# A fused RWKV-7 / RG-LRU decoder step with 32 experts: router and row gather from x1 before its norm, residual and output bias added in the middle of the experts

**Trace summary.** How to read it: one execution, slowest core, us unless ns; L and a number is a source line. 1 busy time by engine, 2 the same in 40 slices (tenths; PEclk the granted TensorE clock), 3 DMA queues, 4 the chain that set the end, 5 groups by cost and what they waited for, 6 DMA issues and landing times.

```text
span 1277.2 us, 15620 instructions
## 1 busy us (share of the span) xinstructions
PE 1195.5 (94%) x6237; PEld 534.8 (42%) x6238; DVE 437.5 (34%) x849; ACT 214.8 (17%) x416; POOL 72.3 (6%) x89
## 2 busy tenths in 40 slices
PE   5999998997999999999999999999999999999994
PEld 3777697975423333333333333333333333333221
DVE  2338556667223222222222222323222222222225
ACT  3255222212201111111111111111111111111113
POOL 6000018311000000000000000000000000000000
PEclk9999989998889999999999999999999999999998
DMA  9973503048889999999999999999999999999993
GB/s 322 336 263 135 196 1 137 1 170 300 331 341 416 427 428 426 428 428 428 428 427 429 429 428 427 429 429 428 429 427 428 428 430 428 428 427 428 428 427 123
DMA packets 53046, 453.51 MB, mean 355 GB/s; under 512 B 6575, under 2 KB 8323, under 8 KB 27916
## 3 DMA queue, kind: packets, MB, share of 16 engines
q1 hardware_dynamic: 50160, 449.64, 84.8%
q10 hardware_dynamic: 2844, 3.28, 0.8%
HBM read 449.38 MB, written 3.52 MB: 355 GB/s over the span
## 4 chain that ended last, share of the span: by engine, by line
PE 76%; DMA 17%; DVE 4%; ACT 2%; issue 1%; SPq 0%; ACTq 0%; DVEq 0%
PE ps L2081 41%; DMA mem<-in_w_up_dram 16%; PE ps L1620 6%; PE ps L1571 5%; PE ps L2053 4%; PE ps L2134 4%; PE ps L1733 3%; PE ps L2071 2%; PE ps L1591 2%; DVE mem L942 2%; PE ps L1880 1%; ACT mem L862 1%; PE ps L1601 1%; PE ps L1727 1%; PE ps L1630 1%
## 5 line engine op out<-in xcount | busy, mean ns | idle before, releaser
L2081 PE MATMUL ps<-mem 128*64 128x512 f32 x3072 | 685.1, 597 | 11.7 <-DMA mem<-in_w_up_dram 11.2
L2081 PEld LDWEIGHTS ps<-mem 128*64 128x64 f32 x3072 | 211.6, 137 | 455.7 <-issue 417.1
L1452 DVE SCALAR_TENSOR_TENSOR mem<-mem 8x512 f32<-8x512 f32 x64 | 47.5, 741 | 298.3 <-ACT mem L872 297.3
L1571 PE MATMUL ps<-mem 128*128 128x128 f32 (+5 forms) x535 | 89.8, 300 | 25.6 <-ACT mem L862 17.4
L1571 PEld LDWEIGHTS ps<-mem 128*128 128x128 f32 (+5 forms) x535 | 67.2, 176 | 67.6 <-DVE mem L1432 27.0
L1442 DVE SCALAR_TENSOR_TENSOR mem<-ps,mem 128x512 f32<-128x512 f32 x128 | 89.6, 739 | 1.7 <-PE ps L2134 1.7
L1421 DVE TENSOR_SCALAR mem<-ps 128x512 f32<-128x512 f32 x32 | 22.1, 692 | 192.3 <-PE ps L2081 192.3
L1425 DVE TENSOR_SCALAR mem<-ps 128x512 f32<-128x512 f32 x32 | 22.1, 692 | 186.6 <-PE ps L2081 186.6
L1620 PE MATMUL ps<-mem 128*128 128x264 f32 x352 | 81.2, 389 | 0.0
L2134 PE MATMUL ps<-mem 64*128 64x512 f32 x256 | 72.3, 641 | 1.5 <-DMA mem<-in_final_g_dram 1.0
L1620 PEld LDWEIGHTS ps<-mem 128*128 128x128 f32 x352 | 66.1, 190 | 14.4 <-issue 3.4
(11 more groups left out here) (258 smaller groups left out, 729.1 us busy)
## 6 DMA issues: line engine op xcount, KB each, us to landing
mem<-in_w_gate_dram SPq DMA_DIRECT2D x64, 2048.0 KB, 24.9
mem<-in_w_up_dram SPq DMA_DIRECT2D x64, 2048.0 KB, 26.8
mem<-in_w_down_dram SPq DMA_DIRECT2D x64, 2048.0 KB, 28.5
mem<-in_w_ada_dram SPq DMA_DIRECT2D x12, 2048.0 KB, 9.6
mem<-in_w_in_dram SPq DMA_DIRECT2D x5, 2048.0 KB, 11.4
mem<-in_w_out_dram SPq DMA_DIRECT2D x1, 4096.0 KB, 13.1
x_scratch<-mem SPq DMA_DIRECT2D x1, 1056.0 KB, 22.8
mem<-x_scratch SPq DMA_DIRECT2D x1, 1056.0 KB, 24.6
```

The source lines that it names most:

```text
L1452: dve.scalar_tensor_tensor(out=v, in0=o_sb[p0:p0 + NB, :], scalar=gatew[p0:p0 + NB, 2, bass.ds(n, 1)], in1=v, op0=ALU.mult, op1=ALU.add).t ...
L1571: return pe.transpose(dst, src, ident[0:src.shape[0], 0:src.shape[0]])
L2081: mm = pe.matmul(bank_[64 * h:64 * h + 64, :], lhsT[:, s0:s0 + 64], w[:, k, 512 * h:512 * h + 512], start=(not bias and k == 0), stop=(k = ...
```

**Starting point.**

- median of 3 runs: 1272.87 us
- the profiled execution's own time: 1279.05 us
- its span in the profile: 1277.2 us
- TensorE busy: 1195.5 us (94%)
- VectorE busy: 437.5 us (34%)
- ScalarE busy: 214.8 us (17%)
- moved by DMA: 453.51 MB, mean 355 GB/s
- granted TensorE clock, mean: 0.976

**Computes.**

```python
def decoder_layer(x, c, ...):
    mod = (silu(c) @ w_ada + b_ada).reshape(B, 6, D)
    shift1, scale1, gate1, shift2, scale2, gate2 = ...
    h = rmsnorm(x, norm1_g) * (1.0 + scale1) + shift1
    proj = h @ w_in
    ya, new_shift, new_wkv = rwkv7_group(proj[..., :N_COLS_A], ...)
    yb, new_conv, new_lru = rglru_group(proj[..., N_COLS_A:], ...)
    mixed = concatenate([ya, yb]) @ w_out
    x = x + gate1 * mixed                       # x1
    h2 = rmsnorm(x, norm2_g) * (1.0 + scale2) + shift2
    x = x + gate2 * moe_ffn(h2)
    return x, states

def moe_ffn(h):
    logits = h @ router_w + router_b
    top_v, top_i = top_k(logits, 4)
    gates = softmax(top_v)
    # for each of the 32 experts e and the rows routed to it:
    gt = min(xb @ w_gate[e] + b_gate[e], 7)
    up = clip(xb @ w_up[e] + b_up[e], -7, 7)
    out = ((up + 1) * gt * sigmoid(1.702 * gt)) @ w_down[e] + b_down[e]
    # y[row] += gate of the row * out

y_prompt, y_sample = rmsnorm(x, final_g)
```

**Patch.** The gate1 residual and the norm's gain and scale2 are still applied to x1, but the reciprocal root and shift2 are not applied ahead of the router. The logits are made of the gained x1, multiplied per row by the root afterwards, and a precomputed row (shift2 times the router's weights, plus its bias) is added. The row turns are made from the same gained x1; the copy out of PSUM multiplies by the root, and shift2 is added when the gathered rows are copied (this copy moves from ScalarE to VectorE). The copy of the down product (also from ScalarE to VectorE) multiplies by gate2, so that y needs no gate at the end. y is started by the first expert's result instead of the bias products; x1 and the gated output bias are added by TensorE and VectorE during experts 16 (samples), 17 and 18 (prompt rows), with x1 kept in SBUF. x1 no longer goes to DRAM and back; shift2 and gate2 rows go through DRAM once before the experts. The turned rows of the gather use the bank of the gather (2) instead of the one of the turned activations (3). The last expert's second scatter uses banks 0 and 1. At the end only the norm is left, in halves of 512 columns, with its table loaded ahead.

```diff
...
@@ -391,6 +395,13 @@
                .then_inc(sem("ld_wout"), 16)


+            for c in range(2):
+                wait_out(sp_, "adaR", 10 + c)
+            sp_.dma_start(mods_dram[1, :, :], gate2[0:NROW, :]).then_inc(sem("mods_out"), 16)
+            for c in range(2):
+                wait_out(sp_, "s2", c)
+            sp_.dma_start(mods_dram[0, :, :], shiftr[0:NROW, :]).then_inc(sem("mods_out"), 16)
+
             mats = [I["w_gate"], I["w_up"], I["w_down"]]

...
@@ -419,23 +430,12 @@

             wait_full(sp_, "mA", DC - 1)
             sp_.wait_ge(sem("states_out"), 16 * 8)
-            load_both(0, 2, 2)
-
+            load(0, 2, 2, 0, sem("w_loaded2_0"))
             wait_full(sp_, "ss2")
             sp_.dma_start(bgu[0:E, :], I["b_gate"][0]).then_inc(sem("ld_bias"), 16)
             sp_.dma_start(bgu[E:2 * E, :], I["b_up"][0]).then_inc(sem("ld_bias"), 16)
+            load(0, 2, 2, 1, sem("w_loaded2_1"))
             load_both(1, 0, 3)
-
-            sp_.wait_ge(sem("x1_done"), 1)
-            sp_.dma_start(x1_dram, x1T.rearrange("p c t -> p (c t)")).then_inc(sem("x1_out"), 16)
-
-            for c in range(2):
-                wait_out(sp_, "g2", c)
-            sp_.dma_start(gate2_dram, gate2[0:NROW, :]).then_inc(sem("gate2_out"), 16)
-
-            for c in range(2):
-                wait_full(sp_, "h2", 2, c)
-            sp_.dma_start(bd[0:E, :], I["b_down"][0]).then_inc(sem("ld_bdown"), 16)

...
@@ -449,18 +449,15 @@
             expert_loads(1, 1, first=1)
             expert_loads(2, 2)
             expert_loads(3, 3)
+            for h in range(2):
+                rows_, cs = slice(E * h, E * h + E), slice(512 * h, 512 * h + 512)
+                sp_.dma_start(bd[rows_, :], I["b_down"][0, :, cs]).then_inc(sem("ld_bdown"), 16)
+                sp_.dma_start(bdp[rows_, :], mods_dram[1, 0:1, cs].broadcast_to([E, 512])).then_inc(sem("ld_bdown"), 16)
             with sp_.Fori(1, E // 4) as i:
                 for r in range(4):
                     expert_loads(4 * i + r, r)

             sp_.wait_ge(sem("down_done"), E - 1)
-            sp_.wait_ge(sem("x1_out"), 16)
-            sp_.wait_ge(sem("gate2_out"), 16)
-            sp_.dma_start(x1o.rearrange("p c t -> p (c t)"), x1_dram).then_inc(sem("ld_end"), 16)
-            sp_.dma_start(g2b[:, :], gate2_dram[0:1, :].broadcast_to([P, D])).then_inc(sem("ld_gate2"), 16)
-            for h in range(2):
...
@@ -582,6 +578,19 @@
                 step(pool.tensor_tensor(sqsum[:, :], sqsum[:, :] if c > 1 else sq2[:, 0, :], sq2[:, c, :], ALU.add),
                      "squares_summed")

+            pool.wait_ge(sem("ld_bdown"), 64)
+            step(pool.tensor_tensor(bdp[0:2 * E, :], bdp[0:2 * E, :], bd[0:2 * E, :], ALU.mult), "bias_gated")
+
+            pool.wait_ge(sem("samples_squared"), 2)
+            for a, b in ((0, 64), (64, 0)):
+                step(pool.tensor_copy(ssx[a:a + NB, :], sss[b:b + NB, :]))
+            for a in (0, 64):
+                step(pool.tensor_tensor(sss[a:a + NB, :], sss[a:a + NB, :], ssx[a:a + NB, :], ALU.add), "samples_summed")
+            pool.wait_ge(sem("ld_end"), 16)
+            for h in range(2):
+                r = slice(64 * h, 64 * h + NB)
+                step(pool.tensor_tensor(gts[r, :], y_s[r, :], fing[r, 512 * h:512 * h + 512], ALU.mult), "samples_gained")
+

         @block.scalar
         def _(act):
...
@@ -812,44 +828,55 @@
             root(2)
             act.wait_ge(sem("sample_state"), 1)
...
+            wait_full(act, "c9")
+            out(act.activation(c9[0:NROW, :], bank("c9")[0:NROW, 0:E], ACT.Copy), "c9")
+            act.wait_ge(sem("mods_out"), 32)
             wait_full(act, "wkv")
             out(act.activation(wkvo[0:HN, :, :].rearrange("p q n -> p (q n)"), bank("wkv")[0:HN, :], ACT.Copy),
                 "wkv")
             wait_out(act, "wkv")
             state(O["wkv_prompt"].rearrange("a b h i j -> i (a b h) j"),
                   wkvo[0:HN, :, :].rearrange("p q (t j) -> p (q t) j", t=2))
-            wait_full(act, "ss2")
-            out(act.activation(rs2[:, :], bank("ss2")[:, 0:NT], ACT.Sqrt, bias=eps1, scale=1.0 / D), "ss2")
             for c in range(DC):
-                act.wait_ge(sem("h2_scaled"), c + 1)
-                mark(act.activation(h2T[:, c, 0:T], h2T[:, c, 0:T], ACT.Identity, bias=mod(3, c, slice(0, 1))),
-                     "h2_done")
+                act.wait_ge(sem("mA_added"), c + 1)
+                mark(act.activation(sq2[:, c, :], x1T[:, c, :], ACT.Square), "sq2_done")
+                if c == 1:
+                    wait_full(act, "cB")
+                    out(act.activation(lgB[:, 0, :], bank("cB")[:, 0:E], ACT.Copy), "cB")
+                    out(act.activation(lgB[0:NB, 1, :], bank("cB")[0:NB, E:2 * E], ACT.Copy), "cB")
+                    act.wait_ge(sem("states_out"), 16 * 8)
+                    wait_out(act, "SU", NCH - 1)
+                    act.wait_ge(sem("state_done"), NCH)
+                    for h in range(2):
+                        cs = slice(512 * h, 512 * h + 512)
+                        act.dma_start(mods[64 * h + NB:64 * h + 64, :, :],
+                                      mods_dram[:, 0:1, cs].rearrange("k r n -> r k n")
+                                      .broadcast_to([SLOTS - NB, 2, 512])).then_inc(sem("ld_mods"), 16)
+                        act.dma_start(mods[64 * h:64 * h + NB, :, :],
+                                      mods_dram[:, 1:NROW, cs].rearrange("k r n -> r k n")).then_inc(sem("ld_mods"), 16)
+
             wait_full(act, "lgT")
             out(act.activation(lgs[:, :], bank("lgT")[:, 0:NT], ACT.Copy), "lgT")
+            wait_full(act, "ss2")
+            b = bank("ss2")[:, 0:96].rearrange("p (t e) -> p t e", t=3)
+            out(act.activation(rs2t[:, 0:2].unsqueeze(2), b[:, 0:2, 0:1], ACT.Sqrt, bias=eps1, scale=1.0 / D), "ss2")
+            out(act.activation(rs2t[0:NB, 2:3], b[0:NB, 2, 0:1], ACT.Sqrt, bias=eps1[0:NB, :], scale=1.0 / D), "ss2")
+            act.wait_ge(sem("rs2_inverted"), 1)
             for t in range(3):
                 for c in range(2):
                     n = P if t < 2 else NB
-                    if (t, c) == (0, 0):
-                        act.wait_ge(sem("gates_in"), 1)
-                        mark(act.activation(ex[:, :, :], ex[:, :, :], ACT.Exp), "gates_exp")
                     wait_full(act, "h2", t, c)
-                    out(act.activation(h2tok[0:n, t, 512 * c:512 * c + 512], bank("h2", t, c)[0:n, :], ACT.Copy),
-                        "h2", t, c)
-            for c in range(2):
-                wait_full(act, "g2", c)
-                out(act.activation(gate2[0:NROW, 512 * c:512 * c + 512], bank("g2", c)[0:NROW, :], ACT.Copy),
-                    "g2", c)
-
-
-            def x_copy(n):
-                act.wait_ge(sem("gathered"), n + 1)
-                act.activation(Xg[:, :], ps[2][:, :], ACT.Copy).then_inc(sem("x_copied"), 1)
+                    out(act.activation(h2tok[0:n, t, 512 * c:512 * c + 512], bank("h2", t, c)[0:n, :], ACT.Copy,
+                                       scale=rs2t[0:n, t:t + 1]), "h2", t, c)
+            act.wait_ge(sem("gates_in"), 1)
+            mark(act.activation(ex[:, :, :], ex[:, :, :], ACT.Exp), "gates_exp")
+

             def xt_copy(n):
                 act.wait_ge(sem("x_turned"), n + 1)
                 first = isinstance(n, int) and n == 0
                 routed = lambda v: v.rearrange("p (k s) -> p k s", s=SLOTS)[:, :, 0 if first else NB:]
-                act.activation(routed(XTg), routed(ps[3][:, :]), ACT.Copy).then_inc(sem("xt_copied"), 1)
+                act.activation(routed(XTg), routed(ps[2][:, :]), ACT.Copy).then_inc(sem("xt_copied"), 1)

             def sigmoid(n):
                 act.wait_ge(sem("g_read"), n + 1)
@@ -865,24 +892,13 @@
                 act.wait_ge(sem("pt_turned"), n + 1)
                 act.activation(PT[:, :], ps[4][:, 0:T], ACT.Copy).then_inc(sem("pt_copied"), 1)

-            def out_copy(n, over=False):
-                act.wait_ge(sem("down_done"), n + 1)
-                if not over and (not isinstance(n, int) or n > 0):
-                    act.wait_ge(sem("ys_added"), 2 * n)
-                act.activation(o_sb[:, :], ps[5][:, :], ACT.Copy).then_inc(sem("out_copied"), 1)
-
-            def block_step(n, last=False, over=False):
+            def block_step(n, last=False):
                 sigmoid(n)
-                if not last:
-                    x_copy(n + 1)
                 at_copy(n)
                 pt_copy(n)
                 if not last:
                     xt_copy(n + 1)
-                out_copy(n, over)
-
-            act.wait_ge(sem("states_out"), 16 * 8)
-            x_copy(0)
+
             xt_copy(0)
             for r in range(4):
                 block_step(r)
...
-                   .then_inc(sem("x1_copied"), 1)
+            act.activation(small[0:1, 40:41], eps1[0:1, :], ACT.Sqrt)
+            act.wait_ge(sem("ys_added"), 2 * E)
```

(409 more changed lines are left out.)

140 lines of the change are left out of this document (71 added, 69 removed).

**Predicted.** The prediction took the experts' weights' stream to set the end; 14 us from the stream ending sooner plus 11 us after the last down product made 25 us, from 1272.9 to 1248 us, range 1241 to 1257.

**Outcome.** Run time went down by 1.1%.

The changed kernel takes 1260.63 us (median of 18 runs, 1257.63 to 1270.62) against 1276.06 us before (18 runs, 1269.02 to 1288.47): ratio 0.9886, 95% interval 0.9856 to 0.9915, 15.4 us between the medians. The profiled execution took 1260.21 us, its span is 1258.4 us, 18.8 us less than the span shown for before. The forecast was 1248 us: the direction was right, the size was 25 us where about 15 came. Of the 12.6 us between 1248 and 1260.63 us, 3.2 us are the starting point: the forecast went from a median of 3 runs (1272.87 us), and over 18 runs the kernel before takes 1276.06 us.

What follows compares the result with a forecast made beforehand.

Steps and rivals of the forecast that it cites:

- The weights' stream sets the end; TensorE counts only where it frees a slot sooner: Experts: 12.58 MB per expert take 29.4 us at 428 GB/s, TensorE needs about 28.2 us; early DMA idleness is paid.
- Expert 0 starts 10 to 11 us sooner because scaling and shifting leave the router path: Router to expert 0: h2's scaling and shifting and gate2 turns go; 1 to 2 us given back to shift and gate weights.
- The idleness at both places, 12 us, goes: Stream idleness: 6.3 us lost until expert 0's first half, 5.6 us at expert 1 behind bias products; about 12 us gone.
- the 1.08 MB that no longer go to DRAM: DMA traffic: 1.08 MB less to DRAM, counted as 2.5 us towards the stream ending sooner.
- About 1 us of new loads: Weights' stream: the change's new loads cost about 1 us, set against the saved DRAM traffic.
- The stream ends 14 us sooner: Experts: about 12 us less idleness and 2.5 us less traffic, against about 1 us of new loads, give about 14 us.
- 11 us saved at the end: After the last down product: 20.4 us to the last store become 9 to 10 us, 11 us saved.
- a late table load: End: one of the items removed, with x1's copies, two products and sums, to reach 9 to 10 us.
- The base work in experts 16 to 18 is hidden: Experts 16 to 18: base work costs TensorE 2 to 3 us each, hidden behind the weights' stream.
- The copies on VectorE could lengthen each step to 30 us: Experts: copies queue behind VectorE's sums, 2 us waits, 30.2 us per expert, about 1287 us; slower by over 1%: 0.02.

Runs made afterwards that it cites:

- the second trace of before: The kernel before the change, unedited, executed and traced once more: 1279.80 us (one run).

**Why the forecast had the direction right and the size wrong.**

**The main cause of the gain.** The time falls by 15.4 us (1276.06 to 1260.63 us) because the stream of the experts' weights, which but for short losses early on runs at 428 GB/s to the end, gets its first slot back 9.6 us sooner (at 326.31 instead of 335.89 us), loses 2.7 us less behind that point, and because 6.5 us are saved after the last down product (29.7 to 23.2 us from its start to the end). These three are the 18.8 us between the two traced spans. Of the 9.6 us, 5.0 us are won ahead of the router and 4.6 us from there to the free slot. That early idleness is paid in full at the end is shown by a run: six idle products after expert 0, as many as the removed bias products, cost the stream 4.2 us near 360 us, put the last down product 4.0 us later after the first load anew, and took the time from 1260.6 to 1265.9 us. That TensorE's own saving in each expert is worth nothing is shown as well: with the turned rows back in the old bank its step is 28.2 us instead of 27.6, and the time is 1260.85 us. The 5.0 and the 4.6 us and the work taken from the end are read from the traces; no run took those edits back one by one.

**Step by step.**

- *The weights' stream sets the end; TensorE counts only where it frees a slot sooner.* Right, by the two runs just named.
- *Expert 0 starts 10 to 11 us sooner because scaling and shifting leave the router path.* Its first gate product does start 12.2 us sooner (319.99 instead of 332.20 us), but only 7.2 us of that come from the router's path, from the end of x1's products to the gate product, which was 28.0 us and is 20.8: the term is mis-sized, and 5.0 us won further in front hid it. Two waits stand in this path. ScalarE waited for the states' stores and then issued four DMAs amid its squares; it was idle for 7.41 us, GpSimd's sums of squares came at 303.4 us, and TensorE waited 1.66 us for them (read in the trace, not tried by a run). And the first row copy stood behind the gate weights and counts, a 2.36 us pause; with the copy put first, the way from gather to gate product shrank by 1.3 us.
- *Not foreseen: 5.0 us ahead of the router.* x1's products end at 299.20 instead of 304.24 us. The forecast had no term for the front part. The rows of gate2 are now made by two short products instead of eight turned ones, and behind the last modulation weights TensorE's clock no longer falls: the products there take 1.92 us (3.35 before) and the 80 behind them 6.14 (7.71). Two traces of before and the traces of the changed kernel and its variants agree; no run isolated which of the edits does it.
- *The idleness at both places, 12 us, goes.* Half right. At expert 1 it went: 424 to 430 GB/s where a mean of 288 GB/s stood for 20 us before (6.5 us; 5.0 us in the second trace of before). At expert 0 4.8 of 7.2 us stayed. The slot came free 9.6 us sooner, but the filling of the slots also began 5.0 us sooner and had less to move (9.0 MB instead of 9.9 MB from there to the free slot, 2.1 us). So the 1.08 MB that no longer go to DRAM, for which the forecast took 2.5 us more off the end, by this account only made the gap longer that was left ahead of the first free slot. Expert 0 also ran partly at half the clock: 6.3 us from the gate product's start to the free slot, and 3.7 in the trace of before that is shown (5.2 in the second). With full products put into the pause ahead of it the clock stayed at 1.0 and it was 3.69 us: the low clock is worth 2.6 us.
- *About 1 us of new loads.* Too low: the bias and gate2 rows (0.26 MB, 0.6 us) hold the stream at 262 GB/s for 6 us, 2.3 us besides their own bytes, 2.9 us in all. Read in the traces, not tried by a run.
- *The stream ends 14 us sooner.* The last down product starts 12.3 us sooner. The sum came close by luck: the 5.0 us in front, which it did not have, made up for what the router, the clock and the loads did not give.
- *11 us saved at the end.* This is the largest error: 6.5 us. In the forecast's own span, from the copy of the last down product to the last store's issue, 20.4 us became 13.1 and not 9 to 10, and from that issue to the end it is 0.8 us longer (2.95 against 2.16 us). The forecast took off "a late table load" and held the root's table to be loaded ahead. The old load was not on the path: it ran beside VectorE's sums. With these sums gone, ScalarE became the path from 1244.62 to 1253.2 us, and there the table was not ready. It was loaded at 1235.45 us, but behind the branch for overflowing experts ScalarE loaded a table again before the squares and another before the root, 1.28 us each. With ScalarE's branch left out both are gone and the end is 2.15 us shorter (the time is 1258.53 us). The page "ScalarE activation tables: per-element evaluation and per-set limits" of the Trainium skill, section "Table sets in the compiler and the runtime", says that the back end places the loads per block, by the longest run; the traces agree in so far as the loads come and go with the branch, and none shows which block the squares and the root were put in. "ScalarE: Activation LUTs" of the Trainium skill, section "What ACT_TABLE_LOAD costs", gives about 1283 ns for the load, as measured here, and a drain of about 1380 ns besides, which this trace does not show: the load from 1246.10 is followed by the square at 1247.40. The rest of the error is the samples, read in the trace and not tried by a run. Their squares stand ahead of the prompt's, so that even without the load the first prompt square starts 0.8 us after the first of VectorE's four sums is done; and the last store is issued at 1255.45 us, behind the sample rows and their two stores on ScalarE, 0.5 us after the store of the other half.
- *The base work in experts 16 to 18 is hidden.* Right: TensorE 50.0 of 50 us busy from 800 to 850 us, the stream at 428 GB/s.
- *The copies on VectorE could lengthen each step to 30 us.* They did not; with TensorE always at work a step is 27.6 us.

**Left open.** The spans differ by 18.8 us, the medians by 15.4. The kernel before spreads from 1268 to 1289 us over all its runs, and both its traces lie 3 us above its median; no better execution of it was traced. The clock has a part in it: in the five fastest executions of before with a clock on record (1268.07 to 1270.00 us) the mean granted clock is 0.984 to 0.986, in the two traced ones 0.976 and 0.978. So part of the gain that is read from the traces, at the places where the clock was low before, may not be there in every execution. Of the 2.7 us between first load anew and last down product, the rows give 6.5 us (360 to 380 us) and 0.8 us (380 to 400 us) of idleness saved and 2.9 of new loads, so some 1.7 us less than these rows give is not traced.

**What to carry to other kernels.**

Where a stream of loads is the limit, count only what moves its first free slot and its early gaps: 0.6 us more in each of the later steps cost nothing (1260.85 against 1260.63 us), and six small products of 4.8 us in all in the first step, with the slower clock behind them, cost 5.3 us. By the account of the traces, fewer bytes ahead of such a gap are worth nothing as long as a gap is left. When the engine that set the path loses its work, follow the next engine to the end: its waits and table loads, hidden until then, are now paid. Here a table loaded ahead of a branch was loaded again behind it, and leaving out the branch gave 2.15 us; other places for the load or the branch were not tried. When work leaves a critical path, look at what the same edit puts on the engines beside it (here four DMA issues and a wait amid ScalarE's squares, and counts ahead of the first copy), and at TensorE's clock in the products that follow.

**What the runs showed of the hardware that was not expected.**

- The granted clock fell from 1.0 (2.4 GHz) to 0.5 (1.2 GHz) in several settings. In the changed kernel it fell after a pause of 2.36 us in a stage of small products, and stayed there until about 325 us although TensorE was busy without a break from 317.6 us on; with the pause filled by 4.56 us of full products it stayed at 1.0. It also fell there with the pause cut to 0.90 us, and behind a pause of 0.76 us in one of two traces of the kernel before. And it fell with no pause at all, at about 353 us, behind six idle products of 32 rows that began at 348.68 us, as behind the bias products of the kernel before (they began at 357.58 us, and the clock is 0.50 from 360.5 us on). In the front part, pauses of 2.11 and 2.19 us were followed by the low level and pauses of 0.55 to 1.74 us were not.
- Four small row loads of 64 KB each were in flight while 16 DMA engines moved 262 GB/s for 6 us with a busy share of 1.02; before and after it the stream ran at 425 to 434 GB/s with the same share.
